# Second 1024 contraction rows of gate and up: from seven 256-row Strassen products plus two plain parts to seven 512-row products

### What does this kernel compute?

```python
D_MODEL = 2048; SEQ = 256; DEPTH = 2
D_FF = -(-8 * D_MODEL // (3 * 256)) * 256        # 5632

def swiglu(h, w_gate, w_up, w_down):
    return (jax.nn.silu(h @ w_gate) * (h @ w_up)) @ w_down

for i in range(DEPTH):
    ...
    h = h + y
    h = h + swiglu(rmsnorm(h, ffn_norm_g[i]), ffn_w_gate[i], ffn_w_up[i], ffn_w_down[i])
```

### What does the change do?

Rows 1024 to 2047 become a second set of seven 512-row products (H1 to H7), like the first set. The parts R1 to R4, G3 and U3 go; a chunk has 18 parts where it had 17. H2 takes the gate rows that G3 had and H3 the up rows that U3 had. Four weight sums are formed in place: H5 and H7 by VectorE, H6 and H4 by GpSimd, each on 128 x 2048. The order of the parts, their landing slots (D0, D1 and D2 now all in slot 4, `row_bc`) and the order of the loads are new, and so are the places of SiLU, of the products with up and of the adds to the residual. The sums of the token tiles for the second set are formed once per layer, from 1024 rows where it was 512. The diff, cut to its core:

```diff
-Q1, Q3, Q5, D0, D1, Q6, D2, Q7, D3, Q2, Q4, G3, U3, R1, R2, R3, R4 = range(17)
+Q1, Q2, Q3, Q4, Q5, Q6, Q7, H1, H2, H3, H4, H5, H6, H7, D0, D1, D2, D3 = range(18)
 DOWN = (D0, D1, D2, D3)
-ORDER = (Q1, R1, Q3, Q5, D0, R2, D1, Q6, D2, Q7, Q2, R3, D3, Q4, R4, G3, U3)
-
-ORDER_LAST = (Q1, R1, Q3, Q5, D0, R2, D1, Q6, Q2, Q7, R3, G3, Q4, R4, U3, D2, D3)
-F_CHUNK = 17
+
+H_SUMS = (H5, H7, H6, H4)
+ORDER = (Q1, H1, Q3, Q5, D0, H5, D1, Q6, H6, H3, D2, Q7, H7, H2, Q4, H4, Q2, D3)
+
+ORDER_LAST = (Q1, H1, Q3, Q5, D0, H5, D1, Q6, H6, H3, Q2, Q7, H7, H2, Q4, H4, D2, D3)
+F_CHUNK = 18
 F_FIRST = 2 * KG
 F_LAST = F_FIRST + F_CHUNK * (FC - 1)
 F_ALL = F_LAST + CC
 
-F_RAW = {Q1: 0, Q5: 0, Q6: 0, Q4: 0, Q3: 1, Q7: 1, R1: 2, R2: 2, R4: 2, R3: 5, D0: 3, D1: 4, D2: 3, Q2: 4, D3: 3, G3: 4,
-         U3: 3}
-F_RAW_LAST = {**F_RAW, Q2: 3, G3: 4, U3: 3, D2: 4, D3: 1}
+F_RAW = {Q1: 0, Q5: 0, Q6: 0, Q4: 0, Q3: 1, Q7: 1, Q2: 1, H1: 2, H5: 2, H6: 2, H4: 2, H3: 3, H2: 3, D3: 3,
+         D0: 4, D1: 4, D2: 4, H7: 5}
+F_RAW_LAST = {**F_RAW, Q2: 4, D3: 1}
...
-    return not (F_FIRST <= q < F_LAST and f_part(q) in (R2, R3, R4))
+    return not (F_FIRST <= q < F_LAST and f_part(q) in H_SUMS)
...
-        s2_sum = [scratch[:, 3328:3584]] + [scratch[:, 2048 + S * n:2304 + S * n] for n in range(3)]
-        s2_hi = [s2_up[:, n, :] for n in range(3)]
-        s2_lo = [s2_low0[:, :]] + [s2_low[:, n, :, :].rearrange("p k s -> p (k s)") for n in range(2)]
-
-        q1, q5, q167 = [scratch[:, 2048 + CH * n:2560 + CH * n] for n in range(3)]
+        s2_sum = [scratch[:, CH * n:CH * n + CH].rearrange("p (k s) -> p k s", k=GK) for n in (6, 0, 1)] + [s2_last_sum[:, :, :]]
+        s2_hi = {2: s2_up[:, :, :], 3: s_hi[:, 0, :, :], 4: s_lo[:, 0, :, :]}
+        s2_lo = {2: s2_low[:, 0, :, :], 3: s2_low[:, 1, :, :], 4: s2_last[:, :, :]}
+        q1, q5 = [scratch[:, 2048 + CH * n:2560 + CH * n] for n in range(2)]
+        q167 = q1
...
+        def t_add(eng, l, c, p, other):
+
+            x = f_raw_tile(l, f_pos(c, p))
+            n = H_SUMS.index(p)
+            if n > 0:
+                eng.wait_ge(t_sum, 4 * chunk_no(l, c) + n)
+            eng.tensor_tensor(x, x, other, ALU.add).then_inc(t_sum, 1)
...
+                    if p == H2:
+                        sp.wait_ge(t_sum, 4 * chunk_no(l, c) + 3)
+                    if p == D3 and c < FC - 1:
+                        sp.wait_ge(t_sum, 4 * chunk_no(l, c) + 4)
...
-                for p in (Q3, R1, D0, D1):
+                for p in (D0, Q3, H1, H3):
                     part(1, p)
                 for c in range(1, FC - 1):
-                    for p in (D2, Q2, D3):
-                        part(c, p)
-                    part(c + 1, Q3)
-                    part(c, G3)
+                    part(c, D1)
+                    part(c, D2)
+                    part(c, H2)
+                    part(c + 1, D0)
+                    part(c, Q2)
                     part_up(c + 1)
-                    part(c, U3)
-                    for p in (Q1, R1, D1, D0):
+                    part(c, D3)
+                    for p in (Q1, H1, Q3, H3):
                         part(c + 1, p)
                 c = FC - 1
-                for p in (Q2, G3, D3, U3, D2):
+                for p in (D1, Q2, H2, D2, D3):
...
-                    for p in (Q5, Q7, Q6, Q4):
-                        add(c, p)
+                    add(c, Q5)
+                    add(c, Q7)
+                    add(c, Q6)
+                    wait_f_lo(pool, l, f_pos(c, H5))
+                    t_add(pool, l, c, H6, f_raw_tile(l, f_pos(c, H3)))
+                    add(c, Q4)
+                    wait_f_lo(pool, l, f_pos(c, H6))
+                    wait_f_in(pool, l, f_pos(c, H2))
+                    t_add(pool, l, c, H4, f_raw_tile(l, f_pos(c, H2)))
...
-                        if c > 0 and t == 0:
-                            act.wait_ge(tile0_done, 2 * chunk_no(l, c) + 1)
-                        else:
-                            wait_f_used(act, l, KG - 1 if c == 0 else max(f_pos(c, G3), f_pos(c, R4)))
+                        wait_f_used(act, l, KG - 1 if c == 0 else max(f_pos(c, p) for p in ((H2, Q2), (H4, Q4))[t]))
...
                 for c in range(1, FC):
                     parts_hi(c, D0)
-                    t1_hi(c)
                     q1_out(c)
                     hidden(c - 1)
-                    t2_hi(c)
-                    parts_hi(c, D1, Q6)
+                    parts_hi(c, H5, D1, Q6, H6)
+                    q5_out(c)
                     if c < FC - 1:
-                        parts_hi(c, D2)
-                        q5_out(c)
-                        parts_hi(c, Q7, Q2)
-                        pair_hi(c, R3)
-                        parts_hi(c, D3, Q4)
-                        t4_hi(c)
+                        parts_hi(c, H3, D2, Q7, H7, H2, Q4, H4)
                         q167_out(c)
-                        parts_hi(c, G3, U3)
-                        parts_hi(c + 1, Q1)
-                        pair_hi(c + 1, R1)
+                        parts_hi(c, Q2, D3)
+                        parts_hi(c + 1, Q1, H1)
                         gate_silu(c)
                         parts_hi(c + 1, Q3, Q5)
...
-                def t1_and_t3(c):
-                    x = f_raw_tile(l, f_pos(c, R1))
-                    wait_f_lo(dve, l, f_pos(c, R1))
-                    dve.tensor_tensor(x[:, 0:PAIR], x[:, 0:PAIR], b12, ALU.add).then_inc(t_sum, 1)
-                    dve.wait_ge(t_sum, 4 * chunk_no(l, c) + 1)
-                    dve.tensor_tensor(b12, b12, b22, ALU.add).then_inc(t_sum, 1)
...
-                def t2_lo_and_t4(c):
-                    q = f_pos(c, R2)
-                    x = f_raw_tile(l, q)
-                    dve.wait_ge(f_hi_done, F_ALL * l + q + 1)
-                    dve.tensor_tensor(f_w_tile(w_lo, l, q)[:, PAIR:], x[:, 0:PAIR],
-                                      hi32(f_w_tile(w_hi, l, q)[:, PAIR:]), ALU.subtract).then_inc(f_lo_done, 1)
-                    wait_f_lo(dve, l, q)
-                    dve.tensor_tensor(x[:, 0:PAIR], x[:, 0:PAIR], x[:, PAIR:], ALU.add).then_inc(t_sum, 1)
...
+                def t1(c):
+                    wait_f_lo(dve, l, f_pos(c, H1))
+                    dve.wait_ge(up_in, 16 * (chunk_no(l, c) + 1))
+                    t_add(dve, l, c, H5, up_raw[:, :])
+
+                def t3(c):
+                    wait_f_in(dve, l, f_pos(c, H3))
+                    t_add(dve, l, c, H7, f_raw_tile(l, f_pos(c, H3)))
 
                 def mix_q1_q6(c):
                     n = chunk_no(l, c)
-                    wait_f_used(dve, l, f_pos(c, Q6))
+                    wait_f_used(dve, l, f_pos(c, H6))
                     dve.wait_ge(q1_done, n + 1)
                     dve.tensor_tensor(ps[:, 1, :], ps[:, 1, :], q1, ALU.add).then_inc(mixed, 1)
                     dve.wait_ge(mixed, 4 * n + 1)
                     dve.wait_ge(q5_done, n + 1)
                     dve.tensor_tensor(q5, q5, ps[:, 1, :], ALU.subtract).then_inc(mixed, 1)
                     dve.wait_ge(mixed, 4 * n + 2)
+                    wait_f_used(dve, l, f_pos(c, H3))
                     dve.tensor_tensor(ps[:, 2, :], ps[:, 2, :], q5, ALU.add).then_inc(mixed, 1)
...
                     parts_lo(c, D0)
-                    t1_lo_and_t2(c)
                     hidden(c - 1)
-                    t2_lo_and_t4(c)
-                    parts_lo(c, D1, Q6)
+                    t3(c)
+                    parts_lo(c, H5, D1, Q6)
                     add(0, f_pos(c, D0))
+                    parts_lo(c, H6, H3)
+                    add(1, f_pos(c, D1))
                     if c < FC - 1:
                         parts_lo(c, D2, Q7)
-                        add(1, f_pos(c, D1))
-                        parts_lo(c, Q2)
                         mix_q1_q6(c)
-                        pair_lo(c, R3)
+                        parts_lo(c, H7, H2)
                         add(2, f_pos(c, D2))
-                        parts_lo(c, D3, Q4)
-                        t4_lo(c)
+                        parts_lo(c, Q4, H4)
                         mix_q7(c)
-                        parts_lo(c, G3)
+                        parts_lo(c, Q2, D3)
+                        parts_lo(c + 1, Q1, H1)
+                        t1(c + 1)
+                        up_mul(c)
+                        parts_lo(c + 1, Q3)
                         add(3, f_pos(c, D3))
-                        parts_lo(c, U3)
-                        parts_lo(c + 1, Q1)
-                        pair_lo(c + 1, R1)
-                        t1_and_t3(c + 1)
-                        parts_lo(c + 1, Q3)
-                        up_mul(c)
                         parts_lo(c + 1, Q5)
...
-                def plain(c, p, bank, j, copied=None):
-
-                    q = f_pos(c, p)
-                    wait_f_lo(pe, l, q)
-                    ins = three_of(q, bank, x_tile(j, 0), False, j == KG - 1)
-                    if j == KG - 1:
-                        ins.then_inc(tile0_done, 1)
```

(174 more changed lines are left out.)

102 lines of the change are left out of this document (36 added, 66 removed).

### What does the profiler show before the change?

The page is one execution under the profiler, slowest core; times in us unless marked ns, Lnnn a source line. Parts: engine busy times, 40 slices in busy tenths (PEclk is TensorE's granted clock), DMA queues, the critical chain, the costliest instruction groups (busy, mean ns, idle before and its releaser), DMA issues.

```text
span 2011.4 us, 25061 instructions
## 1 busy us (share of the span) xinstructions
PE 1959.9 (97%) x9934; PEld 1672.8 (83%) x9934; DVE 1621.0 (81%) x1782; ACT 1143.5 (57%) x1140; POOL 223.4 (11%) x187
## 2 busy tenths in 40 slices
PE   7999799999999999999979999999999999999998
PEld 7999788788888888888868998888888888888886
DVE  7999896888888888888746775488888888888885
ACT  5898644555555555555534554355555555555553
POOL 0555200100011000110001000000110001100002
PEclk9999899999999999999989999999999999999999
DMA  9999364899989999889634534659989899999982
GB/s 278 258 264 260 100 218 144 246 256 278 261 222 242 266 273 271 229 226 270 217 126 145 159 125 143 209 186 261 240 229 266 267 271 238 233 260 263 279 222 114
DMA packets 253830, 453.37 MB, mean 225 GB/s; under 512 B 18708, under 2 KB 60444, under 8 KB 251420
## 3 DMA queue, kind: packets, MB, share of 16 engines
q1 hardware_dynamic: 207968, 349.73, 50.1%
q0 software_dynamic: 44256, 98.57, 28.5%
q10 hardware_dynamic: 1500, 3.61, 0.5%
HBM read 435.10 MB, written 2.10 MB: 217 GB/s over the span
## 4 chain that ended last, share of the span: by engine, by line
PE 83%; DMA 9%; DVE 4%; ACT 2%; issue 2%; SPq 0%; POOL 0%; ACTq 0%; DVEq 0%; POOLq 0%
PE ps L1768 80%; DMA raw<-in_conv_w_pw_dram 4%; DMA w_lo<-raw 3%; DVE w_lo L1158 1%; DMA raw<-in_ffn_w_up_dram 1%; PE ps L2009 1%; ACT w_lo L750 1%; DVE w_lo L1153 0%; PE ps L2263 0%; PE ps L2264 0%; PE ps L2244 0%; PE ps L1818 0%; DMA resid<-in_x_dram 0%; ACT w_hi L745 0%; SPq L547 0%
## 5 line engine op out<-in xcount | busy, mean ns | idle before, releaser
L1158 DVE TENSOR_TENSOR w_lo<-raw,w_hi 128x2048 fp32r<-128x2048 f32 x224 | 509.1, 2289 | 147.2 <-ACT w_hi L895 147.2
L895 ACT ACTIVATE w_hi<-raw 128x2048 fp32r<-128x2048 f32 x224 | 426.0, 1915 | 344.2 <-PE ps L1768 187.5
L1768 PE MATMUL ps<-w_hi,x_hi 128*128 128x512 f32 x1168 | 456.2, 391 | 1.9 <-DVE x_lo L1343 1.0
L1768 PE MATMUL ps<-w_hi,x_lo 128*128 128x512 f32 x1168 | 454.7, 389 | 0.0
L1768 PE MATMUL ps<-w_lo,x_hi 128*128 128x512 f32 x1168 | 454.7, 389 | 0.0
L1768 PE MATMUL ps<-w_hi,a_hi 128*128 128x512 f32 (+1 forms) x768 | 293.2, 382 | 1.4 <-DVE a_lo L1443 1.2
L1768 PE MATMUL ps<-w_lo,a_hi 128*128 128x512 f32 (+1 forms) x768 | 292.4, 381 | 0.0
L1768 PE MATMUL ps<-w_hi,a_lo 128*128 128x512 f32 (+1 forms) x768 | 292.3, 381 | 0.0
L1768 PEld LDWEIGHTS ps<-w_hi,x_hi 128*128 128x128 f32 x1168 | 219.5, 188 | 48.9 <-DVE x_lo L1185 1.4
L1768 PEld LDWEIGHTS ps<-w_hi,x_lo 128*128 128x128 f32 x1168 | 219.4, 188 | 45.9
L1768 PEld LDWEIGHTS ps<-w_lo,x_hi 128*128 128x128 f32 x1168 | 219.5, 188 | 45.3
(11 more groups left out here) (241 smaller groups left out, 2998.0 us busy)
## 6 DMA issues: line engine op xcount, KB each, us to landing
raw<-in_ffn_w_down_dram SPq DMA_DIRECT2D x66, 1024.0 KB, 8.2
raw<-in_ffn_w_up_dram POOLq DMA_DIRECT2D x60, 1024.0 KB, 8.9
raw<-in_ffn_w_gate_dram SPq DMA_DIRECT2D x50, 1024.0 KB, 6.6
raw<-in_ffn_w_up_dram SPq DMA_DIRECT2D x48, 1024.0 KB, 6.4
row_bc<-in_ffn_w_gate_dram SPq DMA_DIRECT2D x38, 1024.0 KB, 6.3
raw<-in_conv_w_pw_dram SPq DMA_DIRECT2D x64, 512.0 KB
row_bc<-in_ffn_w_down_dram SPq DMA_DIRECT2D x22, 1024.0 KB, 5.9
b<-in_ffn_w_up_dram SPq DMA_DIRECT2D x40, 512.0 KB, 5.5
```

The source lines that it names most:

```text
L895: act.activation(f_w_tile(w_hi, l, q), f_raw_tile(l, q), ACT.Copy).then_inc(f_hi_done, 1)
L1158: dve.tensor_tensor(f_w_tile(w_lo, l, q), f_raw_tile(l, q), hi32(f_w_tile(w_hi, l, q)), ALU.subtract).then_inc(f_lo_done, 1)
L1768: ins = pe.matmul(dst, lhsT, rhs, start=first and n == 0, stop=last and n == len(pairs) - 1, skip_group_check=skip)
```

### How fast was the old version?

| what | value |
|---|---|
| measured, median of three | 2011.7 us |
| the profiled execution itself | 2013.22 us, span 2011.4 us |
| TensorE busy | 1959.9 us, 97% |
| VectorE busy | 1621.0 us, 81% |
| ScalarE busy | 1143.5 us, 57% |
| GpSimd busy | 223.4 us, 11% |
| moved by DMA | 453.37 MB, mean 225 GB/s |
| granted TensorE clock, mean | 0.992 |

### Did it help?

The kernel now needs 5.5% more time.

The changed kernel takes 2122.97 us (median of four runs, 2121.05 to 2126.67) beside 2013.01 us for the kernel before: a ratio of 1.0549, 95% interval 1.053 to 1.0567. It is 110 us slower, where 1989 us and a range of 1982 to 2019 us had been forecast. The profiled execution took 2126.67 us, its span is 2124.9 us.

A forecast was written before the change was run, and what follows sets the result against it. The prediction took TensorE, busy 100 of 100 us, as the bound: six fewer matmuls save 27 us over 20 chunks, giving 1985 us if nothing new waits. With small circle waits it predicted 1989 us, range 1982 to 2019.

The forecast's parts named there:

- the saving of 1.35 us: On TensorE, six fewer matmuls a chunk at 0.2255 us each: 1.35 us a chunk, 27 us over 20 chunks.
- VectorE's load of about 56 us: VectorE's work in a chunk, up from 53 us to about 56 of 60.75 us, still below TensorE.
- a circle of waits over the landings of Q5 and D1: From H3's split over H2, H4, D3, Q1, Q5, D0 and D1 to H3's split again: about 60 us a chunk.
- a few tenths of a microsecond: Expected cost per chunk of the circle of about 60 us, hardly under the 60.75 us that TensorE needs.
- strongest way to the other side: The circle takes 63 us a chunk, TensorE waiting for D1 or D3: about 2030 us; slower by over 0.2% had 0.22.
- Two landings: In the circle, Q5 landed and added was put at 8.9 us and D1 landed at 5.9 to 8.2 us.
- The path: The circle's links: H3 split, H2 landed, H4 summed, D3 landed, Q1 split, Q5 landed, D0 split, D1 landed.
- GpSimd's sums: GpSimd's two sums, for H6 and H4, were to take about 5 us each.
- Volume of transfers: Rival in the follow-ups, no chance given: bytes moved set the pace, so exchanging D0 and Q5 leaves 2123 us within 15 us.
- VectorE's load alone: Rival in the follow-ups, no chance given: with all sums on VectorE, 4.6 - 2.4 us more a chunk, 2165 us.

### Why was the prediction wrong?

The outcome: 2123 us where 1989 us had been forecast, a slowdown of 5.5% instead of a gain of 1.2%.

**What was right.** TensorE lost six matmuls a chunk, 120 in all. In the kernel with D0 ahead of Q5 and GpSimd's sums cut away, the best chunk, in which TensorE never waited, took 60.9 us where it had taken 62.10, so the saving of 1.35 us that had been forecast is there when nothing waits. But even there the mean chunk took 62.6 us, and in no kernel measured did the chunks as a whole become shorter. VectorE's load of about 56 us was right: 54.5 to 54.7 us busy were measured in that kernel, 57.2 of 68.6 in the changed one, where 2.4 us are time for which it was held. And the danger was named: a circle of waits over the landings of Q5 and D1.

**The step that failed: the circle's length.** It was summed to "about 60 us", to cost "a few tenths of a microsecond", with 63 us as the "strongest way to the other side". The circle that set the pace took 68.6 us. Three things in the sum were wrong.

1. *Two landings were priced at medians that do not hold where they stand.* For Q5's added transfer and D1's together 14.8 to 17.1 us had been put down (8.9, and 5.9 to 8.2). In the 18 chunks in which the chain of waits shows both they took 18.2 to 21.0 us, 11.23 and 9.39 us in one of them. D1's transfer starts 1.9 us behind Q6's added one in all 20 chunks, so the two are under way together, and it took 9.3 to 11.6 us; the page's median for D1's group, 5.7 us, is that of D0, D1 and D2, of which D0 and D2 took 4.8 to 7.1 us but for D0 in the first chunk of each layer. That Q6's transfer is what makes D1's slow was not tried by itself.
2. *The path was drawn through the wrong nodes.* The prediction went over H2's landing, GpSimd's sum H4 and D3's landing. None of them is in the chain of waits of the changed kernel. The real one goes from D1's split through TensorE (D1 and Q6, 10.62 us), which frees a weight slot, then through VectorE's in-order queue from Q7's split to Q4's, and then over the landing of the next chunk's Q1 (5.3 to 7.7 us), for which the prediction had no term. That is so in 15 of 18 chunks; in the other three VectorE's queue itself is the longer way, 24.2 us without a gap as far as Q1's split. With GpSimd's sums cut away a third way showed, 66.2 us long: TensorE as far as Q4, and the weight slot that Q4 frees for Q1.
3. *GpSimd's sums were priced as if they ran beside VectorE.* They take about the expected time, 4.8 us in the mean, but while one runs, a VectorE instruction with two operands in SBUF does not progress: the split of H7 took 4.66 us or more in place of 2.28, in all 20 chunks. In the kernel before, GpSimd's elementwise work on two SBUF tensors ran only beside VectorE instructions with one operand in PSUM (the taps of the convolution, the last adds to the residual), so its trace did not show it. By the Trainium skill, "SBUF — State Buffer", section "SBUF: two separate sides", the port pair that the two share is an exclusive lock, taken for a whole instruction by whichever starts first, and against a GpSimd instruction that reads SBUF it matters for VectorE operations "with two SBUF inputs"; the trace agrees in both directions: with D1's transfer left out, GpSimd's sum took 6.58 us instead of 4.6 where VectorE was first.

**What it cost on top.** Each of the 20 waits before D1, of 3.4 to 5.9 us, was followed by matmuls at half rate. In the chunk looked at, eleven of them were 0.43 us apart (the first gap 0.60) instead of 0.2255, with a granted clock of 0.56 in the five microseconds around the restart (its two levels are 2.4 and 1.2 GHz, and the spacing of 0.43 us is that of the lower one). That is 2.2 us, a third of the 6.5 us by which a chunk grew, and no term of the prediction. By the Trainium skill, "TensorE: Matmul & The Clock Gate", section "Back-to-back issue gap", a matmul of N columns at the low clock takes a gap of about N / 1.2 ns; an estimate from it is 427 ns for 512 columns, and the trace agrees.

**The main cause.** TensorE waits in every chunk for D1, 95 us in all, because D1 shares its landing slot with D0, D0 is split after Q5, and Q5 waits for its added transfer. The waits and the low clock behind them (20 times 2.2 us, an estimate) make 139 us; against them stand the 27 us of matmuls saved and 11 us of waits at the end of the first layer that the kernel before had and the changed one has not. That leaves some 101 of the 110 us measured, by this estimate. Exchanging Q5 and D0, with all work and all transfers as they were, brought 2123 us to 2074 us. Leaving out D1's transfer brought 2078 us (one run), with the wait gone but both of GpSimd's sums now holding VectorE. GpSimd's sums are the second half: with the exchange made, cutting them away brought 2074 us to 2009 us (ratio to the kernel before 0.9975, 0.9954 to 0.9997). Alone each of the two is worth less, 49 and 29 us, and together 114 us. One reason is that several paths are nearly equally long: take one away, and the next is the limit. Another is that after the exchange GpSimd's sum for H6 no longer falls into VectorE's pause but on the split of D1, which it held in 19 of 20 chunks, and TensorE went on waiting 2.5 to 2.8 us for it.

**The rivals.** Volume of transfers: it was the same at 2123, 2074 and 2009 us, so it is out. VectorE's load alone: the changed kernel with two more sums on VectorE and none on GpSimd was 12 us faster, not slower, so it is out for the change as made; but it comes next: with the exchange made and all sums on VectorE the kernel took 2037 us, with VectorE at 90 to 93%. A TensorE that never waits would reach 2013 - 20 x 1.35 = 1986 us. The fastest kernel, with D0 ahead of Q5 and without GpSimd's sums, still lacked 22 us of that, although it too has lost the 11 us of waits at the end of the first layer: its chunks took between 60.9 and 63.7 us, 62.6 in the mean, and one of the longer ones had TensorE idle for 1.8 us. What for was not tried by itself and stays open. The fastest kernel that computes all of the reference took 2037 us, so no order of the work tried here makes the change pay.

**The chances.** Slower had been given 0.22, and its time 2030 us. From an engine busy 100 of 100 us the gain was reasoned forward, although the circle as summed, with its own uncertainty of several microseconds, left it 0.75 us of room. With a margin smaller than the spread of a single landing (4.8 to 11.6 us for D0, D1 and D2 in the changed kernel), slower was at least as likely as faster.

### What carries over to other kernels?

When a change removes work from the engine that sets the pace, sum every circle that leads from a buffer's release back to itself, over every slot that it passes: landing, split, use, release, and the in-order queue of each engine passed. Price transfers by the longest landing near others in flight, not by the median, and call it safe only if it leaves more room than that. Do not count GpSimd's elementwise work on SBUF as free beside a VectorE that is busy 85 to 95% with two-operand instructions: here two sums of 4.6 us on GpSimd cost more than on VectorE in 2.29 us each, by 12 us in one order of the work and by 36 in the other. And after taking one path away, look again at where the other engine's work now falls.

### What did the runs show of the hardware?

- A GpSimd tensor_tensor on SBUF and a VectorE tensor_tensor with both inputs in SBUF exclude each other for a whole instruction, and the recorded duration of the one that comes second contains its wait (4.66 us for a split of 2.28 us in the changed kernel, 5.73 us with D0 ahead of Q5, 6.58 us for a sum of 4.6 us). With one input in PSUM, VectorE ran at its 0.69 us beside it.
- D1's transfer of 1 MB, issued 1.9 us behind Q6's adding one, took 9.3 to 11.6 us in all 20 chunks of the changed kernel; D0's and D2's, of the same size and into the same slot, took 4.8 to 7.1 us, but for D0's 9.7 us in the first chunk of each layer.
- The 20 waits of TensorE before D1 in the changed kernel, 3.4 to 5.9 us, were each followed by some 7 to 14 matmuls 0.43 us apart, as at 1.2 GHz, where 0.2255 us is the rule at 2.4 GHz. Shorter pauses went either way: in the kernel without D1's landing a pause of 2.00 us was followed by eight such matmuls and one of 2.05 us by none.
